# Mixture of experts on one core: from pairs of experts in rounds to one expert behind the other

### What is the reference?

```python
def moe_ffn(h, w_router, router_bias, w1, w3, w2):
    """Group-limited top-2 MoE. h (T, D); w1/w3 (E, D, F); w2 (E, F, D). Router shared across layers."""
    t = h.shape[0]
    scores = jax.nn.sigmoid(jnp.dot(h.astype(jnp.float32), w_router.astype(jnp.float32)))
    sel = scores + router_bias.astype(jnp.float32)
    group_score = jnp.sum(lax.top_k(sel.reshape(t, N_GROUPS, EXPERTS_PER_GROUP), GROUP_SCORE_K)[0], axis=-1)
    best_group = jnp.argmax(group_score, axis=-1)
    expert_group = jnp.arange(N_EXPERTS) // EXPERTS_PER_GROUP
    sel = jnp.where(expert_group[None, :] == best_group[:, None], sel, -jnp.inf)
    _, idx = lax.top_k(sel, TOP_K)
    wts = jnp.take_along_axis(scores, idx, axis=-1)
    wts = wts / jnp.sum(wts, axis=-1, keepdims=True)
    gate = jnp.sum(jax.nn.one_hot(idx, N_EXPERTS, dtype=jnp.float32) * wts[..., None], axis=1)
    out = jnp.zeros(h.shape, jnp.float32)
    for e in range(N_EXPERTS):
        a = jax.nn.silu(h @ w1[e]) * (h @ w3[e])
        out = out + gate[:, e:e + 1] * (a @ w2[e]).astype(jnp.float32)
    return out.astype(h.dtype)
```

### What was edited?

The pairs and rounds are gone. Each expert has a loop of its own over its own units, which are numbered one behind the other over all experts. On TensorE there is thus a loop body for each of the 16 experts of a layer, and within a unit no product of the next unit stands between the steps of the present one: after w1 and w3 come half of the next unit's turning, the turning of the gated product, the other half, and w2. Expert e has its weights in buffer half e % 2; SyncE loads those of expert e + 2 once the last unit of expert e has used them. The token buffer `xs` holds one unit instead of two. Fewer rows of `pass_in` and `pass_out` are filled at the start (17 chunks of 128 rows each instead of 24), and the table is shorter.

```diff
@@ -33,8 +33,8 @@
 N_TURNED = 4
 STAGED = 60 + 16 + 32
 U = P // 2
-PAIRS = E // 2
-ROUNDS = 24
+UNITS = 2 * E
+ROWS = U * UNITS + P

...
@@ -503,24 +498,25 @@

             return C_CTX * layer, N_CTX * layer

-        def rounds_of(eng, layer):
-
-            at = ROUNDS + PAIRS - 1
-            last = eng.value_load(steps[0:1, layer, at:at + 1], min_val=PAIRS * (layer + 1) - 1, max_val=ROUNDS * (layer + 1) - 1)
-            if layer == 0:
-                return 0, last
-            return eng.snap(eng.value_load(steps[0:1, 0, at:at + 1], min_val=PAIRS - 1, max_val=ROUNDS - 1) + 1), last
-
-        def within(eng, r, first):
+        def units_upto(eng, layer, e):
+
+            return eng.value_load(steps[0:1, layer, e:e + 1], min_val=e + E * layer, max_val=UNITS * (layer + 1))
+
+        def units_of(eng, layer):
+
+            last = units_upto(eng, layer, E)
+            return (units_upto(eng, layer, 0), last) if layer else (0, last)
+
+        def within(eng, u, first):

             if isinstance(first, int):
-                return r
-            return eng.snap(nc.s_assert_within(r - first, 0, ROUNDS - 1,
-                                               skip_runtime_bounds_check_because="a layer has no more than ROUNDS rounds"))
-
-        def rows_of(eng, r, half, first):
-
-            return ds(within(eng, r, first) * U + U * ROUNDS * half, U)
+                return u
+            return eng.snap(nc.s_assert_within(u - first, 0, UNITS,
+                                               skip_runtime_bounds_check_because="a layer has no more than UNITS units"))
+
+        def rows_of(eng, u, first):
+
+            return ds(within(eng, u, first) * U, U)

...
@@ -671,20 +667,18 @@
                 for half in range(2):
                     for what in range(3):
                         if layer == 0 and (half, what) == (0, 2):
-                            sp.wait_ge(xs_in[1], 32)
+                            sp.wait_ge(xs_in, 32)
                         slot_free(sp, last_slot - RING + 1 + 3 * half + what)
                         load_expert(layer, half, half, what)
                 sp.wait_ge(tabled, layer + 1)
-                with sp.Fori(1, PAIRS) as p:
-                    done = sp.value_load(steps[0:1, layer, ds(p + (ROUNDS - 1), 1)], min_val=0, max_val=2 * ROUNDS)
-                    for half in range(2):
-                        e = sp.snap(2 * p + half)
-
-                        sp.wait_ge(up_summed, 2 * done + (half + 1))
-                        for what in range(2):
-                            load_expert(layer, e, half, what)
-                        sp.wait_ge(down_summed, 2 * done + (half + 2))
-                        load_expert(layer, e, half, 2)
+                for e in range(2, E):
+                    done = units_upto(sp, layer, e - 1)
+
+                    sp.wait_ge(up_summed, done)
+                    for what in range(2):
+                        load_expert(layer, e, e % 2, what)
+                    sp.wait_ge(down_summed, done + 1)
+                    load_expert(layer, e, e % 2, 2)
...
@@ -812,11 +806,11 @@
             pool.wait_ge(cell_step, 1 + 6 * H_A)
             pool.memset(work[:, 8224:10272], 0.0).then_inc(area_zeroed, 1)

-            def load_unit(r, half, first):
-
-                rows = rows_of(pool, r, half, first)
+            def load_unit(u, first):
+
+                rows = rows_of(pool, u, first)
                 for k in range(2):
-                    pool.dma_start(xs[U * k:U * k + U, half, :], pass_in[rows, 512 * k:512 * k + 512]).then_inc(xs_in[half], 16)
+                    pool.dma_start(xs[U * k:U * k + U, :], pass_in[rows, 512 * k:512 * k + 512]).then_inc(xs_in, 16)

             def experts(layer):
...
@@ -827,24 +821,22 @@
                 pool.affine_select(out=before, in_=ones[:, :], compare_op=ALU.is_gt, fill=0.0,
...
+                first, last = units_of(pool, layer)
                 pool.wait_ge(tok_stored, 16 * (8 + 4 * layer))
-                for half in range(2):
-                    load_unit(first, half, first)
-                with pool.Fori(first, last) as r:
-                    for half in range(2):
-
-                        pool.wait_ge(xs_turned, 2 * r + (half + 1))
-                        load_unit(r + 1, half, first)
-
-                pool.wait_ge(ye_stored, last * 64 + 65)
+                load_unit(first, first)
+                with pool.Fori(first, last) as u:
+
+                    pool.wait_ge(xs_turned, u + (1 + layer))
+                    load_unit(u + 1, first)
+
+                pool.wait_ge(ye_stored, last * 32 + 1)
                 pool.tensor_tensor(small[:, 46:47], epsv[:, :], epsv[:, :], ALU.mult)
                 for ch in range(c0, C):
...
@@ -1276,32 +1268,23 @@
                     act.activation(acts[:, :, :], bank[1][:, 0:256].rearrange("p (t e) -> p t e", e=P), ACT.Copy).then_inc(
...
                 act.wait_ge(tabled, layer + 1)
-                first, last = rounds_of(act, layer)
-                he_out(2 * first)
-                silu_out(2 * first)
-                he_out(2 * first + 1)
-                with act.Fori(first, last) as r:
-                    for half in range(2):
-                        u = 2 * r + half
-                        silu_out(u + 1)
-                        acts_out(u)
-                        he_out(u + 2)
-                        ye_out(u, r, half)
-                u = 2 * last
-                silu_out(u + 1)
-                for half in range(2):
-                    acts_out(u + half)
-                    ye_out(u + half, last, half)
+                first, last = units_of(act, layer)
+                he_out(first)
+                with act.Fori(first, last) as u:
+                    silu_out(u)
+                    acts_out(u)
+                    he_out(u + 1)
+                    ye_out(u)
                 for ch in range(c0, C):
...
@@ -1815,45 +1797,35 @@
                 step(dve.scalar_tensor_tensor(over[:, :, :], iota[:, 0:8].unsqueeze(1).broadcast_to([P, E, 8]), float(U),
                                               count[:, :].unsqueeze(2).broadcast_to([P, E, 8]), ALU.mult, ALU.is_le))
                 step(dve.tensor_reduce(n_unit[:, :], over[:, :, :], AX.X, ALU.add))
-                step(dve.tensor_reduce(n_round[:, :], n_unit.rearrange("p (j two) -> p j two", two=2), AX.X, ALU.max))
-                step(dve.tensor_tensor_scan(upto_p[:, :], ones[:, 0:PAIRS], n_round[:, :], 0.0, ALU.mult, ALU.add))
-                step(dve.tensor_tensor(start_p[:, :], upto_p[:, :], n_round[:, :], ALU.subtract))
-                step(dve.scalar_tensor_tensor(unit_at.rearrange("p (j two) -> p j two", two=2),
-                                              start_p[:, :].unsqueeze(2).broadcast_to([P, PAIRS, 2]), float(U),
-                                              half_at[:, :].unsqueeze(1).broadcast_to([P, PAIRS, 2]), ALU.mult, ALU.add))
+                step(dve.tensor_tensor_scan(upto[:, :], ones[:, 0:E], n_unit[:, :], 0.0, ALU.mult, ALU.add))
+                step(dve.tensor_tensor(unit_at[:, :], upto[:, :], n_unit[:, :], ALU.subtract))
+                step(dve.tensor_scalar(unit_at[:, :], unit_at[:, :], float(U), None, ALU.mult))
                 step(dve.tensor_tensor(rank[:, c0:, :], rank[:, c0:, :], unit_at[:, :].unsqueeze(1).broadcast_to([P, nc_, E]),
                                        ALU.add))
                 for k, oh in ((0, fi), (1, sd)):
                     step(dve.tensor_tensor(tmp[:, c0:, :], oh, rank[:, c0:, :], ALU.mult))
                     step(dve.tensor_reduce(pos[:, c0:, k], tmp[:, c0:, :], AX.X, ALU.add))
-                n_ = ROUNDS
                 dve.tensor_copy(slot_of[:, c0:, :], pos[:, c0:, :]).then_inc(rows_chosen, 1)

-                i0 = ids_f[0:1, :, :]
-                step(dve.tensor_tensor(i0, upto_p[0:1, :].unsqueeze(1).broadcast_to([1, n_, PAIRS]),
-                                       iota[0:1, 0:n_].unsqueeze(2).broadcast_to([1, n_, PAIRS]), ALU.is_le))
-                step(dve.tensor_reduce(table[0:1, :], i0, AX.X, ALU.add))
-                step(dve.tensor_scalar(steps[:, layer, 0:n_], table[0:1, :], float(PAIRS - 1), None, ALU.min))
-
                 if layer == 0:
-                    step(dve.tensor_copy(small[0:1, 47:48], upto_p[0:1, PAIRS - 1:PAIRS]))
-                    dve.tensor_scalar(steps[:, 0, n_:n_ + PAIRS], upto_p[0:1, :], -1.0, None, ALU.add).then_inc(tabled, 1)
+                    step(dve.tensor_copy(small[0:1, 47:48], upto[0:1, E - 1:E]))
+                    step(dve.tensor_scalar(steps[:, 0, 0:1], upto[0:1, 0:1], 0.0, None, ALU.mult))
+                    dve.tensor_copy(steps[:, 0, 1:E + 1], upto[0:1, :]).then_inc(tabled, 1)
                 else:
-                    dve.tensor_scalar(steps[:, 1, n_:n_ + PAIRS], upto_p[0:1, :], small[0:1, 47:48], -1.0, ALU.add, ALU.add).then_inc(tabled, 1)
+                    step(dve.tensor_copy(steps[:, 1, 0:1], small[0:1, 47:48]))
```

(134 more changed lines are left out.)

### What does the profiler show before the change?

One profiled execution on the slowest core, in us unless ns is written; L12 is line 12 of the kernel. 1 busy time (PEld: TensorE's weight loads), 2 busy tenths in 40 slices (PEclk: granted clock), 3 DMA queues, 4 the chain that ended last, 5 costly groups with the idle time before them and its releaser, 6 DMA issues. The chain is left out here.

```text
span 1762.1 us, 21624 instructions
## 1 busy us (share of the span) xinstructions
PE 1504.5 (85%) x8175; PEld 862.4 (49%) x8176; DVE 502.1 (28%) x1249; ACT 394.6 (22%) x744; POOL 246.5 (14%) x436
## 2 busy tenths in 40 slices
PE   7998998899897689978896899999988488787984
PEld 3443545666573344534443455556667344343542
DVE  1465676433424000000000324445664300000001
ACT  4325203334214111111111411121111211111114
POOL 4011071000001100000001012223341110000000
PEclk9999999999999799989898899999999788889996
DMA  9992333376823787799782810061030379999642
GB/s 352 411 387 77 117 121 105 110 273 218 295 83 145 268 308 269 265 392 401 299 321 82 323 49 1 1 239 49 1 144 1 143 261 399 389 399 388 239 151 84
DMA packets 118588, 377.09 MB, mean 214 GB/s; under 512 B 27175, under 2 KB 27331, under 8 KB 110331
## 3 DMA queue, kind: packets, MB, share of 16 engines
q1 hardware_dynamic: 99520, 337.07, 51.0%
q0 software_dynamic: 8160, 24.76, 4.1%
q10 hardware_dynamic: 10843, 14.41, 2.6%
HBM read 326.74 MB, written 49.32 MB: 213 GB/s over the span
## 5 line engine op out<-in xcount | busy, mean ns | idle before, releaser
L2537 PE MATMUL bank<-ring,work 128*64 128x256 f32 x2944 | 380.0, 417 | 95.7 <-DMA ring<-in_w 93.3
L2537 PEld LDWEIGHTS bank<-ring,work 128*64 128x64 f32 x2944 | 224.8, 151 | 253.6 <-DMA ring<-in_w 117.8
L1856 DVE TENSOR_TENSOR work<-work,bank 128x256 f32<-128x256 f32 x46 | 19.4, 421 | 660.8 <-PE bank L2537 660.8
L2556 PE MATMUL bank<-ring,work 128*64 128x512 f32 x736 | 169.7, 603 | 4.4 <-ACT work L1276 4.4
L2369 PE MATMUL bank<-uT,ring 128*128 128x512 f32 (+1 forms) x384 | 148.6, 524 | 0.0
L2083 PE MATMUL bank<-uT,ring 128*128 128x512 f32 x320 | 139.2, 593 | 0.0
L819 POOL DMA_DIRECT2D work<-pass_in x92 | 48.4, 526 | 553.8 <-PE bank L2528 540.6
L2083 PEld LDWEIGHTS bank<-uT,ring 128*128 128x128 f32 x320 | 60.2, 190 | 74.0 <-issue 74.0
L2556 PEld LDWEIGHTS bank<-ring,work 128*64 128x64 f32 x736 | 49.9, 137 | 91.8 <-issue 91.5
L2399 PE MATMUL bank<-work 128*128 128x128 f32 x512 | 75.8, 292 | 19.8 <-DVE work L1912 15.5
L2399 PEld LDWEIGHTS bank<-work 128*128 128x128 f32 x512 | 70.8, 201 | 44.8 <-DVE work L1912 21.3
(11 more groups left out here) (358 smaller groups left out, 1592.1 us busy)
## 6 DMA issues: line engine op xcount, KB each, us to landing
ring<-in_w SPq DMA_DIRECT2D x96, 2048.0 KB, 14.7
ring<-in_w_mod SPq DMA_DIRECT2D x24, 2048.0 KB, 9.7
ring<-in_c_w_in SPq DMA_DIRECT2D x10, 2048.0 KB, 11.7
ring<-in_ab_w_in SPq DMA_DIRECT2D x8, 2048.0 KB, 16.5
pass_in<-level SPq DMA_DIRECT2D x24, 512.0 KB, 13.1
pass_out<-level SPq DMA_DIRECT2D x24, 512.0 KB, 12.3
work<-pass_in POOLq DMA_DIRECT2D x92, 128.0 KB, 7.3
pass_out<-work ACTq DMA_DIRECT2D x92, 128.0 KB, 8.2
```

The costliest lines, as they stand in the source:

```text
L2537: mm = pe.matmul(bank[2 + what][o:o + U, 0:256], he[:, k % 4, U * (k // 4):U * (k // 4) + U], w[:, k, 256 * s:256 * s + 256], start=(k == ...
L2556: mm = pe.matmul(bank[4][o:o + U, :], acts[:, f % 2, U * (f // 2):U * (f // 2) + U], w[:, f, 512 * s:512 * s + 512], start=(f == 0), stop= ...
```

### How fast was the old version?

| | us |
|---|---|
| kernel before, median of 3 runs | 1767.01 (1765.04 to 1767.89) |
| the profiled execution | 1763.73, span 1762.1 |
| PE busy in the span | 1504.5 (85%) |
| DMA in the chain that ended last | 9%, of it ring<-in_w 8% |
| VectorE's gating product, once for each unit | x46 (26 in layer 0, 20 in layer 1) |
| PE idle ahead of L2537, of it released by the weights' DMA | 95.7, of it 93.3 |
| load of one of an expert's three weights (2048 KB), issue to landing | 14.7, x96 |

### Did it help?

The kernel now needs 4.1% less time.

The changed kernel takes 1691.48 us, median of 4 runs (1685.10 to 1698.94), against 1766.03 us for the kernel before, also of 4 runs (1763.16 to 1767.89): a ratio of 0.9587, 95% interval 0.9545 to 0.9629. It is 74.5 us faster. The forecast was 1706 us, 61 us faster, within 1677 to 1742. The profiled execution is the fastest of the four: 1685.1 us, span 1683.4, which is 78.7 us less than the span of before (1762.1). What follows is read from these two executions, so it adds up to 78.7 and not to 74.5.

A forecast was written before the change was run, and what follows sets the result against it. Expert loops were taken as bound by TensorE in two-round pairs and by weight loads in one-round pairs. Layer 0 -36, layer 1 -19 and -15, loop entries +9 summed to -61 us, hence 1706 us, range 1677 to 1742.

The forecast's parts named there:

- That TensorE bounds the full experts and the loads the small ones: Expert loops: TensorE bounds two-round pairs (51.4 us each in layer 0), weight loads one-round pairs (17.3 us an expert).
- That layer 0 would save 36 us: Layer 0, five two-round pairs: 257 us becomes about 17.7 x 12.5 = 221, as units filling only a round's half go.
- A unit of 12.5 us: Expert loops: a unit of 11.6 us becomes 12.5, showing the gating product (0.42) and copy ahead of w2 (0.38), with hand-overs.
- That in layer 1 a second unit is worked while the next weights load: Layer 1, last two pairs: 53.6 us becomes about 34.6 for two experts, 19 saved; the last pair's 43.1 becomes 17 to 30, 15 saved.
- Loop entries: Expert loops: each entry, a fresh body for TensorE, costs some 0.3 us for each of 32 experts, 9 us.
- The shorter fill of the buffers: Filling of buffers at the start: the shorter fill lies behind other work; no gain was counted.
- The rival: Expert loops: nearly all loaded experts have two units of 14.5 us; five pairs 290 us, layer 1 gives back 20; 1780 us; slower 0.06.

### Why was the prediction right, and which of its terms were off?

The kernel became 74.5 us faster, 0.9587 of its time (0.9545 to 0.9629). The forecast was 61 us in a range of 25 to 90, so direction and size were right. Several terms were not, and it is partly luck that they nearly cancelled.

The cause has two parts of about equal weight. First, three units out of 46 are no longer worked, because an expert no longer runs as many units as its fuller neighbour. Putting them back into the new kernel lengthened the expert loops by 33.8 us, 3.3 of them where no unit was put back. Second, with the same 46 units one behind the other the loops still took 32.3 us less than in pairs, since TensorE waits less for weights. In pairs the weights of two experts are first used 11.6 us apart, and in each of the first three pairs of layer 0, all with two rounds, the second expert's came late: its first gating product stood 16.8 us behind the one before it instead of 11.5. One behind the other, a full expert works 24.2 us on one set while the next one (17.2 us of loading) comes in, and the first 14 products of layer 0 stand 12.1 us apart without a wait. With only a quarter of the weights loaded from the third expert on, the two orders took 293.8 and 290.4 us in layer 0, where with all weights they took 351.3 and 320.5. A further 10.2 us come from the ends of the two loops (4.4 and 5.8).

Step by step:

- That TensorE bounds the full experts and the loads the small ones: right for the small ones, and half right for the full ones in pairs. A pair of two rounds took 51.4 us, and four units without a wait are 46.4; the other 5 us were a wait for weights that the forecast did not name, and that is what the new order took away. For the six small experts in the middle of layer 0 the forecast had no gain. They took 103.6 us from the first product of the first to that of the expert behind them, and take 97.6 now, and 97.5 with the dropped units put back, so these 6.0 us are the order's too.
- That layer 0 would save 36 us by having 17 or 18 units in the loaded experts instead of 20: the step that failed. There are 19, so only one unit went, and at the forecast's own 12.5 us a unit that is 257 - 237.5 = 19.5 us. The loaded experts gave 24.8 us, and layer 0 with the small ones 30.8; 23.9 of that came with no unit dropped, from the waits that went. The forecast counted the waits in the 257 us of the pairs and none in the new order, without saying why they would go, so its size was near the truth for a partly wrong reason.
- A unit of 12.5 us, since the gating product and the copy ahead of w2 stand in the open: measured 12.1. Half the next unit's turning stands over the gating product and half over the copy, so TensorE is idle for 0.21 and 0.30 us and not for the whole of both.
- That in layer 1 a second unit is worked while the next weights load, 34 us in the last four experts: right, and in the right place. The first 12 units took 195.5 us up to the first product of the 13th before and after; the four last experts took 96.7 us from their first to last product and now take 61.5, 35.2 less. Two dropped units and fewer waits are both in it: with the units put back these four experts took 85.0 us. What bounded them was TensorE, and not the loads as in the forecast (34.6 us for two experts): the first three units took 36.8 us, and no wait in them was longer than 0.7.
- Loop entries at 0.3 us each, 9 us: wrong, and a price that no row of before stood behind. Products stand 12.10 us apart across the entries as within the loops; 16 loop bodies cost nothing that shows.
- The ends: left out. The pairs ended with two w2 products one behind the other and a wait of 2.19 us for a copy between them. Now one unit's is left, 10.2 us less for both layers. In layer 1, 1.7 us of it are a second w2 product that took 5.35 us instead of 3.65.
- The shorter fill of the buffers was said to change nothing: the first product came at 594.20 before and at 593.95 after.

With the measured terms put in, 61 becomes 78.7, the difference of the two traces: 11.2 less for the loaded experts of layer 0, then 6.0 more for the small ones, 1.2 for layer 1, 9 for the entries, 10.2 for the ends and 2.5 outside these stretches. The rival, that the single token buffer and cold loops would make a unit 14.5 us long, did not happen: no unit that had its weights took more than 12.6.

Early release of a buffer is not the main thing. When each even expert's successor was loaded only at the point where the pairs loaded it, the kernel took 1702.0 us, 10.5 more, and the full experts at the start of layer 0 still had no wait.

### What carries over to other kernels?

Where work items share weights, order the items so that the uses of one set stand together: the loading of the next set then has all of them to hide behind, and this can be worth more than a tighter pipeline within an item (each unit became 0.5 us longer here, and the kernel 74.5 us shorter). Before pricing a dropped item, look at where it stood: one that was put back into a wait for weights cost 6.9 us, and two that were put back where the weights were there cost 23.6. When costing a pair or a round structure, look at its last round too, since what runs unoverlapped there is paid in every layer. And count what follows a wait with it: a block of matmuls took 6.54 us behind one, at a granted clock of 0.55, instead of 3.67.

### What did the hardware show that was not expected?

ScalarE now loads its table in every unit, 43 times for the silu (L1264, 1283 ns each, 55.2 us in all), where the kernel before did so twice for all its units. Before, the first silu of a layer stood ahead of the loop, and now all of them stand in it; whether that is the reason was not tried. It costs no time here: in the unit shown the silu is done at 663.62 and w3's last product runs until 666.4. The Trainium skill, "ScalarE: Activation LUTs", section "What ACT_TABLE_LOAD costs", gives about 1283 ns for the load and about 1380 ns for a drain with it. By that rule a load costs more than its own row. The trace agrees for the load (1283 ns). Ahead of it stand 1.69 us without an instruction that counts as busy, in which ScalarE also issues the unit's two stores (1.14 us), so how much of it is a drain is not shown.

While the weights bound layer 1 after the change, from its fourth to its thirteenth product, an expert's 6.29 MB took 17.5 us, 360 GB/s, with the tokens' traffic on top; in layer 0 it was about 17.2. The DMA view of the window from 1380 to 1640 us after:

```profile
DMA packets 15788, 97.19 MB, mean 374 GB/s; under 512 B 1760, under 2 KB 1760, under 8 KB 12192
```

The Trainium skill, "DMA: Bandwidth & Descriptors", section "Where 436 GB/s comes from", gives about 358 GB/s as the bound of HBM for one core. The measured 374, tokens included (both directions), is somewhat above it, and over the six small experts of layer 0 it was 395 GB/s, so here the measurement decides. By 358 GB/s alone the estimate for an expert's weights would be 17.6 us.
